# The subtractions of the late weight units moved from GpSimd to VectorE in a fused attention, mLSTM and feed-forward block

**Profiler page.** How to read it: one execution, slowest core, us unless ns; L and a number is a source line. 1 busy time by engine, 2 the same in 40 slices (tenths; PEclk the granted TensorE clock), 3 DMA queues, 4 the chain that set the end, 5 groups by cost and what they waited for, 6 DMA issues and landing times.

```text
span 430.6 us, 5119 instructions; the slowest of 8 cores (418.9 to 430.6 us)
## 1 busy us (share of the span) xinstructions
PE 409.0 (95%) x2019; PEld 333.9 (78%) x2019; DVE 275.2 (64%) x311; ACT 221.2 (51%) x257; POOL 99.1 (23%) x68
## 2 busy tenths in 40 slices
PE   6899979999999999699997999999999899999996
PEld 5688858888888888488886789998555688888895
DVE  2361333634898225975059688636675999999991
ACT  3366551610122433120488687426635898887760
POOL 4051041020202202487229434444000000000000
PEclk9999989999999999899999999999999999999999
DMA  7999650031111117211047554484867999999941
GB/s 182 246 296 335 207 190 13 2 97 49 50 49 49 50 49 245 77 70 50 0 146 234 206 191 158 165 321 147 290 242 249 312 319 345 342 322 312 354 185 49
DMA packets 22144, 77.45 MB, mean 180 GB/s; under 512 B 2756, under 2 KB 3156, under 8 KB 22120
## 3 DMA queue, kind: packets, MB, share of 16 engines
q1 hardware_dynamic: 21816, 76.77, 54.0%
q0 software_dynamic: 304, 0.35, 0.5%
HBM read 76.52 MB, written 0.52 MB: 179 GB/s over the span
## 4 chain that ended last, share of the span: by engine, by line
PE 71%; DVE 13%; DMA 9%; SPq 3%; issue 2%; ACT 2%; DVEq 0%
PE PS L429 6%; PE PS L430 6%; PE PS L431 6%; DMA W_raw<-w_slots 6%; PE PS L820 5%; PE PS L822 4%; PE PS L821 4%; DMA xT<-x_by_dim 4%; PE PS L443 3%; PE PS L444 3%; PE PS L442 3%; PE PS L687 3%; PE PS L694 3%; PE PS L689 3%; PE PS L688 3%; DVE W_lo L410 2%
## 5 line engine op out<-in xcount | busy, mean ns | idle before, releaser
L893 ACT ACTIVATE W_hi<-W_raw 128x1024 fp32r<-128x1024 f32 x113 | 117.1, 1058 | 82.0 <-PE PS L431 21.8
L410 DVE TENSOR_TENSOR W_lo<-W_raw,W_hi 128x1024 fp32r<-128x1024 f32 x84 | 100.0, 1241 | 33.9 <-ACT W_hi L893 33.3
L410 POOL TENSOR_TENSOR W_lo<-W_raw,W_hi 128x1024 fp32r<-128x1024 f32 x29 | 72.9, 2521 | 124.4 <-ACT W_hi L893 124.4
L429 PE MATMUL PS<-W_hi,actT_hi 128*128 128x512 f32 x128 | 50.6, 396 | 3.9 <-DVE em_col L1341 3.9
L430 PE MATMUL PS<-W_lo,actT_hi 128*128 128x512 f32 x128 | 50.6, 395 | 0.0
L431 PE MATMUL PS<-W_hi,actT_lo 128*128 128x512 f32 x128 | 50.5, 394 | 0.0
L820 PE MATMUL PS<-W_hi,h_hi 128*128 128x512 f32 (+1 forms) x96 | 36.6, 381 | 1.4 <-DVE W_lo L410 1.4
L822 PE MATMUL PS<-W_hi,h_lo 128*128 128x512 f32 (+1 forms) x96 | 35.9, 374 | 0.0
L821 PE MATMUL PS<-W_lo,h_hi 128*128 128x512 f32 (+1 forms) x96 | 35.7, 372 | 0.0
L429 PEld LDWEIGHTS PS<-W_hi,actT_hi 128*128 128x128 f32 x128 | 24.4, 191 | 10.1 <-DVE q_aug L1337 4.3
L488 PE MATMUL PS<-W_hi,actT_hi 128*128 128x512 f32 x64 | 25.3, 396 | 4.0 <-DVE actT_lo L1160 4.0
(11 more groups left out here) (249 smaller groups left out, 777.6 us busy)
## 6 DMA issues: line engine op xcount, KB each, us to landing
W_raw<-w_slots SPq DMA_DIRECT2D x125, 512.0 KB, 6.6
X<-x SPq DMA_DIRECT2D x8, 512.0 KB, 13.7
xT<-x_by_dim SPq DMA_DIRECT2D x7, 512.0 KB, 10.3
W_raw<-w_slots SPq DMA_DIRECT2D x2, 256.0 KB, 4.8
g_ffn_bc<-g_ffn SPq DMA_DIRECT2D x1, 512.0 KB, 4.6
x_own<-x SPq DMA_DIRECT2D x1, 512.0 KB, 7.2
G_raw<-w_gates SPq DMA_DIRECT2D x1, 448.0 KB, 8.8
xT<-x_by_dim SPq DMA_DIRECT2D x1, 384.0 KB, 5.6
```

The source lines that it names most:

```text
L410: return engine.tensor_tensor(lo, raw(n), hi.bitcast(F32), ALU.subtract)
L429: pe.matmul(PS[:, t, :], actT_hi[:, k, tok], hi[:, cols], start=k == 0, stop=False)
L893: act.activation(parts(n)[0], raw(n), ACT.Copy).then_inc(hi_set, 1)
```

**Starting point.**

| What | Value |
| --- | --- |
| Time, median of 3 runs | 430.03 us (430.03 to 431.54) |
| Profiled execution, its own time | 432.41 us |
| Span of its slowest core (core 4) | 430.6 us |
| Spans of all cores | 418.9 to 430.6 us |
| TensorE busy | 409.0 us, 95% |
| VectorE busy | 275.2 us, 64% |
| ScalarE busy | 221.2 us, 51% |
| GpSimd busy | 99.1 us, 23% |
| W_lo on VectorE (L410) | 84 of 128x1024, mean 1241 ns |
| W_lo on GpSimd (L410) | 29 of 128x1024, mean 2521 ns |
| Granted TensorE clock, core 4 | 0.992 |

**Computes.**

```python
h = rms_norm(x, g_mix)
proj = h @ w_in                       # split into qa ka va fa qb kb vb ib fb ob ga gb
ya = fox_attention(rms_norm(qa, g_q), rms_norm(ka, g_k), va, log_sigmoid(fa + b))   # 8 heads of 64
qb, kb = split(causal_conv_silu(concat(qb, kb), conv_w, conv_b))
hb = mlstm_chunkwise(qb, kb, vb, ib + b_i, log_sigmoid(fb + b_f))                   # 4 heads of 128
yb = head_layer_norm(hb, g_ml) * sigmoid(ob)
x = x + (sigmoid(ga) * (ya @ w_fox_out) + sigmoid(gb) * (yb @ w_mlstm_out)) @ w_o
x = x + (silu(rms_norm(x, g_ffn) @ w_gate) * (rms_norm(x, g_ffn) @ w_up)) @ w_down
```

**Change tried.** From unit ob on GpSimd makes no low part; VectorE makes those 20 more (84 become 104). VectorE's list gets them at fixed places: three of ob before the heads, the fourth just ahead of the first maximum, one or two within each head, one ahead of the mLSTM products (`weigh`), and the four of gb1 between and behind those. Within a head the order becomes: maximum, next keys' low part, one weight slot, scaling of the head before, copy of the probabilities, a second weight slot in some heads, arguments of the mLSTM weights.

`lo(n)` makes slot n's low part if `ON_POOL` gives it to the calling engine. `FILL_AT` is (0, 2, 4, 5, 7, 8, 9, 10, 11, 12) and `FILL_NEXT` the twelve slots of ga0, ga1 and gb0.

```diff
@@ _on_pool
-    return True if n >= FIRST["ob"] else n % 2 == 1
+    return n < FIRST["ob"] and n % 2 == 1
@@ VectorE
-            lo(*unit("ob"))
+            lo(*unit("ob", 0, 3))
...
-            for h in range(FOX_HEADS):
-                dve.wait_ge(score_mm, h + 1)
-                dve.tensor_reduce(nmax[:, h:h + 1], banks(2, 2), AX_X, ALU.max, negate=True).then_inc(nmax_set, 1)
+            lo(FIRST["ob"] + 3)
+            def weight_args(h):
...
+            for h in range(FOX_HEADS):
+                dve.wait_ge(score_mm, h + 1)
+                dve.tensor_reduce(nmax[:, h:h + 1], banks(2, 2), AX_X, ALU.max, negate=True).then_inc(nmax_set, 1)
+                if h + 1 < FOX_HEADS:
+                    keys_lo(h + 1)
+                lo(*FILL_NEXT[FILL_AT[h]:FILL_AT[h] + 1])
                 if h:
                     y_out(h - 1)
-                if h + 1 < FOX_HEADS:
-                    keys_lo(h + 1)
                 dve.wait_ge(probT_mm, h + 1)
...
                 dve.tensor_copy(probT[:, h % 2].rearrange("p b q -> p (b q)"), banks(4, 2)).then_inc(probT_set, 1)
+                lo(*FILL_NEXT[FILL_AT[h] + 1:FILL_AT[h + 1]])
+                weight_args(h)
             y_out(FOX_HEADS - 1)
+            lo(*FILL_NEXT[FILL_AT[FOX_HEADS]:])
...
             weigh(1)
+            lo(FIRST["gb1"])
...
             weigh(2)
+            lo(FIRST["gb1"] + 1)
             weigh(3)
+            lo(FIRST["gb1"] + 2)
...
-            lo(FIRST["fox"])
+            lo(FIRST["gb1"] + 3, FIRST["fox"])
@@ GpSimd
-            lo(*range(FIRST["ob"], FIRST["fox"]))
```

**Estimate beforehand.** TensorE was taken to bound the kernel, with VectorE sometimes doing so in the heads. 3.0 - 0.6 - 0.6 = 1.8 us, taken as 2.0 with small waits: 430.0 becomes 428.0 us, range 425.8 to 430.4.

**After the run.** Change in run time: -0.56%.

Over 20 runs each, the kernel with the change takes 428.99 us and the kernel before 430.56 us (medians), 1.6 us less. Taken over the fast runs alone (no half of the chip slowed down, and within 1.5% of the kernel's fastest), the ratio of the times is 0.9944, with a 95% interval of 0.9919 to 0.9969: faster by 2.4 us, between 1.3 and 3.5 us.

The account below looks back on a forecast made before the run.

Parts of the forecast that it names:

- The main cause: In the heads: GpSimd's subtractions stretch VectorE operations; removing this saves 2.2 us ahead of the first maximum, 6.8 us within the heads.
- The gain in the first heads: Early stall, TensorE's wait for the next keys' low part, shrinks: the third head's scores start about 3 us earlier.
- VectorE's work would fit: In the heads: 12 added subtractions, 14.9 us, bring VectorE from 40.73 to 48.8 us busy, about what TensorE needs.
- The path to slower: VectorE waits within heads, each about 0.8 us, delay the following maximum: 5 us lost over six heads, 432 us; slower 0.11.
- the order was counted as a help: Within a head: the next keys no longer stand behind the adds; no size of its own was given.
- The loss by two subtractions in the fourth head: Fourth head, with two subtractions on VectorE: its maximum comes late and gives 0.6 us back.
- The loss behind the heads: After the mLSTM products: two subtractions, 2.5 us, enter VectorE's path to yb; 1.9 us comes back, net 0.6 us lost.
- the 0.2 us for small waits: Small waits that go: they raise the summed gain from 1.8 us to the 2.0 us taken.

**Why the prediction was right, and where a step of it was not.**

The prediction was 428.0 us, 2.0 us faster, in a range of 425.8 to 430.4; measured was 428.99 us, with a ratio of 0.9944, 2.4 us faster (1.3 to 3.5). The cause that it named holds; the sum is nearer than its terms deserve, as the misses below partly cancel.

**The main cause: GpSimd's subtractions held up VectorE, and the change takes them away.** The prediction read this from a cast of 2.64 us, an add of 1.99 us and a mask add of 2.37 us while GpSimd subtracted. After the change they take 0.42, 0.67 and 0.29 us. That the subtractions did it was shown by the kernel before with its order untouched and GpSimd writing zeros at the same places in place of subtracting: the adds and mask adds became short, TensorE waited for no engine in the heads (on a core that no late load disturbed), and the stretch from the first head's scores to the yb transposes fell from 81.94 to 76.90 us. The add took 0.67 us while memsets ran; in the kernel before with only VectorE's order changed it took 2.82 us when it began 0.1 us behind a GpSimd subtraction. For the adds, which have two SBUF inputs, this agrees with the Trainium skill, "SBUF — State Buffer", section "Who interferes with whom": a VectorE instruction with two SBUF inputs contends with a GpSimd instruction that reads SBUF, and not with one that only writes. The cast has a single input and is not that case: it took 1.18 us beside memsets, between 2.64 beside subtractions and 0.42 beside nothing.

The order had a part in where the loss fell. TensorE's 2.6 us wait for the next keys needed stretched operations and their place ahead of the keys: with only the order changed, the first three steps from head to head took 20.31 us instead of 22.66, and the wait was gone, but the whole stretch grew to 88.23 us.

**The gain in the first heads was sized right.** A step is here the distance from one head's last score product to the next head's. About 3 us by the third head was said, and 3.02 us measured over the two steps to it (15.35 us before, 12.33 after), 3.03 over three (22.66 and 19.63). With zeros on GpSimd and nothing added to VectorE three steps took 18.74 us, so 0.9 us of what the contention had cost there did not come back.

**That VectorE's work would fit held, but not that it would be without slack.** 48.8 us of 49 was the estimate. In the same window of the slowest core 45.32 us were measured, and 46.3 in the window that lies over the heads as before (223.63 to 272.63 us): 11 subtractions at 1.21 us fell into it, 13.3 us, where 12 at 1.24 had been added. The path to slower, by which each head would lose 0.8 us, did not come: of the seven steps from head to head three became shorter, three stayed within 0.03 us, and one grew.

**The step that failed: the order was counted as a help.** The prediction said that the next keys no longer stand behind the adds, as a part of the gain. With the move kept and the arguments of the mLSTM weights put back ahead of the next keys the first three steps kept 2.92 of the 3.03 us, and the stretch took 79.50 us against 80.50: on top of the move the new order costs 1.0 us. In the old place the arguments (0.68 us, with the mask 0.97) delay the next keys, for which TensorE then did not wait; in the new one they stand directly ahead of the next maximum. In the fifth head that maximum started 2.2 us behind the end of its scores, and 1.3 us with the arguments in the old place. Without the move the new order removed the wait for the keys but harmed the later heads: 446.22 us against 439.55, since in six heads the add or the mask add then ran into a GpSimd subtraction directly ahead of the next maximum, and TensorE waited 7.7 us for probabilities.

**The loss by two subtractions in the fourth head was half as large in the sum as measured.** 0.6 us was said. The trace of the kernel after (core 4; the first line is the end of the scores, then come VectorE, ScalarE and TensorE) shows the chain:

```profile
237.03 0.23 PE L599 MATMUL PS<-mask_bf,ident_bf 128*128 128x128 bf16 x1
...
237.44 1.22 DVE L410 TENSOR_TENSOR W_lo<-W_raw,W_hi 128x1024 fp32r<-128x1024 f32 x1
238.57 0.69 DVE L1398 TENSOR_TENSOR wT<-negM_bc,u_col 128x512 f32<-128x512 f32 x1
239.29 0.29 DVE L1402 TENSOR_TENSOR wT<-wT,mask_ml 128x128 f32<-128x128 f32 x1
239.50 1.22 DVE L1406 TENSOR_REDUCE nmax<-PS 128x1 f32<-128x1024 f32 x1
...
240.75 1.11 ACT L1038 ACTIVATE prob<-PS,nmax 128x1024 f32<-128x1024 f32 x1 [1.56 <-DVE nmax L1406]
...
242.01 1.09 PE L608 MATMUL PS<-ident,prob 128*128 128x128 f32 x8 [0.70 <-ACT prob L1038]
```

The maximum starts 2.2 us behind the end of its scores (239.50 less 237.26), ScalarE idles 1.56 us for it and TensorE 0.70 us. The step from the fifth head to the sixth took 7.12 us instead of 5.91, 1.2 us lost, of which the idle row shows 0.70. By the start times, the transposes of the probabilities (L608) began 1.10 us behind the product before them, and the next scores 1.13 us behind the transposes; one head later, with no wait, these are 0.23 and 0.79 us. Why the second distance grows too, the traces don't show. With the second subtraction moved on to later heads the step took 5.99 us.

**The loss behind the heads** was said to be 0.6 us and is 0.8 us: 0.53 in the step from the transposes of Y to those of yb, which is the part that the sum had, and 0.26 in the step from the eighth head to Y, which it didn't have and which was gone with the arguments in the old place. With the four subtractions of unit gb1 back on GpSimd the step to yb was 24.22 us again, as before. So 3.5 us gained (3.03 and 0.46 in the fourth step), less 1.2 and 0.8, leaves 1.4 us in the trace, where 1.8 was summed and 2.0 taken. The fourth step's 0.46 us stood in no term, and the 0.2 us for small waits has no single counterpart: that the sum came so near is in part luck.

**What stays open.** The timed gain, 2.4 us, is larger than the 1.4 us between undisturbed cores of the two traces, though the interval reaches down to 1.3, and the medians of all 20 runs differ by 1.6. The mean of the eight cores from the first scores to the end also gives 1.4 (207.58 less 206.17), though two cores before with a dip of the clock and two after with a late load are in it. Nothing in the traces shows a second gain, and none was tested. The 1.0 us of the order is read from traces; the two kernels were not timed side by side.

**What to carry to other kernels.**

When an operation of VectorE is several times longer than its twin of the same shape, look at what GpSimd does at that moment before anything else: work taken off VectorE can cost it more than it saves. Here the 20 subtractions on GpSimd cost 5.0 us against zeros written in their place, and half of that returned when VectorE did them itself in the old order (81.94 to 79.50 us). The same 0.7 to 1.0 us of arguments cost nothing in most heads, and delayed TensorE mainly where they came on top of a second subtraction directly ahead of the maximum that it waits for; so try a move and a reordering apart, since here, in the stretch of the heads, one brought 2.4 us and the other took 1.0 back.

**What the runs showed of the hardware that I had not expected.**

- Two engines can fall into step. With only the order changed, the adds of the fifth, sixth and seventh head all began 0.1 us behind a GpSimd subtraction (251.88 and 251.96, 259.40 and 259.49, 267.25 and 267.33), and took 2.8 us instead of 0.68. Both chains start at the end of ScalarE's probabilities: TensorE's transposes and VectorE's copy lead to the add, two ScalarE operations to the subtraction.
- A GpSimd instruction that only writes held some VectorE operations too: a 64x512 cast took 1.18 us beside memsets on all eight cores, against 0.42 alone, while the adds beside memsets kept their 0.67 us.
- A load appears once the stall above it is gone. On cores 6 and 7 of the kernel after the first step took 7.2 and 7.3 us instead of 5.7, since ScalarE waited for a weight slot. Its waits and those of TensorE on core 6, from 212 to 223 us:

```profile
DVE kT_both L1381 <- ACT kT_aug L1003: 1.7, 1, 1.7
ACT W_hi L893 <- DMA W_raw<-w_slots: 1.6, 1, 1.6
PE PS L608 <- ACT prob L1038: 1.2, 1, 1.2
```

  Before, all eight cores took 7.4 us for this step, and on none of them did ScalarE wait more than 0.2 us for a load there. Three cores of the kernel in which GpSimd wrote zeros show it too (6.97 to 7.13 us).
- The clock can dip for a single head: on core 1 of the kernel before, the step from the third head to the fourth took 8.88 us instead of 7.31, with no wait in it, at a granted clock of 0.82, a mean between 2.4 and 1.2 GHz. Core 2 did the same (8.82 us). TensorE had waited 1.71 us for the keys shortly before, but so it had on the cores without a dip, so what set it off stays open:

```profile
227.30:236.10 8.80, 8.80 (x51) 7.67 (x50) 4.10 (x6) 5.84 (x7) 1.83 (x1) 0.82 0.56 180
```
